# A fourth group of block products in the late FFN input pairs, with four units taken out of the ring

### What does this kernel compute?

```python
def swiglu(x, w_in, w_out):
    gate, up = jnp.split(x @ w_in, 2, axis=-1)
    return (jax.nn.silu(gate) * up) @ w_out
...
h = h + 0.5 * swiglu(rmsnorm(h, ffn1_norm[l]), ffn1_w_in[l], ffn1_w_out[l])
...
h = h + 0.5 * swiglu(rmsnorm(h, ffn2_norm[l]), ffn2_w_in[l], ffn2_w_out[l])
```

### What was edited?

In the late pairs of both FFNs (j = 5 to 10) there are four groups and eight plain units: 4 x 21 + 8 x 12 = 180 matmuls. The order on TensorE is group, side unit, four times over, then four plain up units. The four side units are gate units that don't pass through the ring: SP loads each into one of two buffers `side_raw`, ScalarE writes the hi part and the negated hi part (`side_lo`), and GpSimd issues an adding DMA that reads the same 512 KB of weights again and adds them to `side_lo`. So the ring serves 12 units in such a pair instead of 16. VectorE finishes the pair before's inner chunk behind the four groups (`hidden`), where it did so behind the second, and SP sends it after the pair's last load. The gate sums are drained after the last side unit. The inputs' fourth sums are made in the first pair.

```diff
+MIXES = 4
+SIDE = 4
+LATE_RING = PAIR - SIDE
+LATE_FAST_AT = [2 * s for s in range(MIXES)]
+LATE_END = 2 * MIXES
+LATE_SIDE = [(0, MIXES + x) for x in range(SIDE)]
+LATE_PLAIN = [(1, u) for u in range(MIXES, U8)]
+LATE_SIDE_LOAD_AT = [0, 2, 7, 9]
...
 GpSimd
+            def side_parts_added(w, base):
+                for j in range(DC + 1, FJ):
+                    for x in range(SIDE):
+                        eng.wait_ge(side_split, side_number(base, j, x) + 1)
+                        eng.dma_start(side_lo[x][:].rearrange("p k n -> p (k n)"), w[PAIR * j + LATE_RING + x],
+                                      accum_op=ALU.add).then_inc(side_added[x], 16)
...
 ScalarE
+                def side_split_of(j, x):
...
+                    eng.wait_ge(side_used, side_used_by(base, j, x) - SIDE)
+                    eng.activation(side_hi[x][:], side_raw[x % 2][:], ACT.Copy)
+                    eng.activation(side_lo[x][:], side_raw[x % 2][:], ACT.Copy, scale=-1.0).then_inc(side_split, 1)
...
+                def late_pair(j, more):
+                    for s in range(MIXES):
+                        eng.wait_ge(t1_done, late_count(base, j, s) + 1)
+                        late_split(j, LATE_FAST_AT[s])
+                        late_split(j, LATE_FAST_AT[s] + 1)
+                        sums_hi(s, late_count(base, j, s))
+                        if s < 2:
+                            side_split_of(j, 2 + s)
+                        elif more:
+                            side_split_of(j + 1, s - 2)
+                    late_split(j, LATE_END)
+                    eng.wait_ge(w_used, late_unit(base, j) + LATE_END)
+                    eng.activation(copy_p1, sum_p1, ACT.Copy).then_inc(p1_copied, 1)
+                    late_split(j, LATE_END + 1)
+                    late_split(j, LATE_END + 2)
+                    eng.wait_ge(gate_added, fast_pairs[base] + j)
+                    for t in range(NT):
+                        last = eng.activation(stage[:, t], stage[:, t], ACT.Silu,
+                                              scale=rstd[:, stat(rs), t:t + 1])
+                    last.then_inc(silu_done, 1)
+                    late_split(j, LATE_END + 3)
...
 VectorE
+                def late_pair(j):
...
+                    for s in range(MIXES):
+                        p, count = LATE_FAST_AT[s], late_count(base, j, s) + 1
+                        weight_sums(s, p, count, late_loads_of(base, j, p), late_loads_of(base, j, p + 1))
+                        late_lo(p)
+                        late_lo(p + 1)
+                        sums_lo(count)
+                        if s == 0:
+                            up_drained(j - 1, late_unit(base, j))
+                    late_lo(LATE_END)
+                    hidden(j - 1, 0)
+                    hidden(j - 1, 1)
+                    late_lo(LATE_END + 1)
...
+                    eng.wait_ge(p1_copied, done)
+                    eng.tensor_tensor(shared[:, 0], sum_p6, copy_p1, ALU.add).then_inc(p6_added, 1)
+                    eng.wait_ge(p6_added, done)
+                    eng.tensor_tensor(shared[:, 1], shared[:, 0], sum_p7, ALU.subtract).then_inc(p7_added, 1)
+                    late_lo(LATE_END + 2)
+                    eng.wait_ge(side_used, side_used_by(base, j, SIDE - 1))
+                    eng.wait_ge(sent, 16 * number(TURNS, hid) + 16 * j)
+                    eng.tensor_tensor(stage[:, 0], acc[:, 0], copy_p1, ALU.add)
+                    eng.wait_ge(p7_added, done)
+                    eng.tensor_tensor(stage[:, 1], acc[:, 1], shared[:, 1], ALU.add).then_inc(gate_added, 1)
...
+                    eng.tensor_tensor(shared[:], shared[:], p5, ALU.subtract).then_inc(gate_read, 1)
+                    late_lo(LATE_END + 3)
...
 TensorE
+                with eng.Fori(DC + 1, FJ) as j:
+                    eng.wait_ge(gate_read, silus[base] + j)
+                    for s in range(MIXES):
+                        p = LATE_FAST_AT[s]
+                        fast(j, s, p, late_unit(base, j) + p, late_count(base, j, s), MIXES)
+                        late_side(j, s)
+                    for p in range(LATE_END, LATE_RING):
+                        eng.wait_ge(w_lo_done, late_unit(base, j) + p + 1)
+                        plain(*LATE_PLAIN[p - LATE_END], lambda i: ring_block(p, i), MIXES).then_inc(w_used, 1)
```

More of the change, by code:

```diff
@@ L50 @@
 GATE_END = PAIR_ORDER.index((0, U8 - 1)) + 1
-UP_START = PAIR_ORDER.index((1, FAST))
+MIXES = 4
[6 more added lines that the diff above has]
+LATE_SIDE_LOAD_AT = [0, 2, 7, 9]
 SEND_AT = 12
@@ L62 @@
 LATE_IN_TP = 3
-X_MIX_AT = [5, 7, 9]
-H3_MIX_AT = [9, 11, 13]
+X_MIX_AT = [5, 7, 9, 12]
+H3_MIX_AT = [7, 9, 11, 13]
 X_SQUARES_AT = [10, 11, 15, 15]
@@ L110 @@
 OUT_TURN_AT = [OUT_FAST_AT[1][1] + 2, OUT_FAST_AT[1][4] + 2]
+EARLY_UNITS = PAIR * (DC + 1)
 FFN1_IN = 0
-FFN1_OUT = FFN1_IN + 2 * FJ * U8
+FFN1_OUT = FFN1_IN + EARLY_UNITS + LATE_RING * (FJ - 1 - DC)
 MIX_IN = FFN1_OUT + DC * U22
@@ L119 @@
 FFN2_IN = CO + DC * U8
-FFN2_OUT = FFN2_IN + 2 * FJ * U8
+FFN2_OUT = FFN2_IN + FFN1_OUT - FFN1_IN
 UNITS = FFN2_OUT + DC * U22
@@ L317, in encoder_block @@
         with ExitStack() as region:
+            side_hi, side_lo = [], []
+            for i in range(SIDE):
+                side_hi.append(sb(f"side_hi{i}", [P, UK, CH], f32r, region))
+                side_lo.append(sb(f"side_lo{i}", [P, UK, CH], f32r, region))
+                if i == 2:
+                    sb("mixes_between", [P, 4, TOK], f32r, region)
+            side_raw = [sb(f"side_raw{b}", [P, UK, CH], f32, region) for b in range(2)]
+            last_mix_hi = sb("last_mix_hi", [P, 4, P], f32r, region)
+            last_mix_lo = sb("last_mix_lo", [P, 4, P], f32r, region)
+        with ExitStack() as region:
             qk_t = sb("qk_t", [P, 2 * HEADS_B, TOK], f32, region)
@@ L396, in encoder_block @@
         w_used = sem("w_used")
+        side_loaded = [sem(f"side_loaded{b}") for b in range(2)]
+        side_split = sem("side_split")
+        side_added = [sem(f"side_added{x}") for x in range(SIDE)]
+        side_used = sem("side_used")
         t_full = sem("t_full")
@@ L514, in encoder_block, with late_count, late_unit, side_number @@
         fast_pairs = {FFN1_IN: 0, FFN2_IN: FJ - 1}
+        late_pairs = FJ - 1 - DC
         def fast_count(base, j, s):
-            return FAST * fast_pairs[base] - FAST + s + FAST * j
-        def fast_done(base):
-            return base + PAIR * (FJ - 1) + FAST_END
+            return (FAST * DC + MIXES * late_pairs) * (fast_pairs[base] > 0) - FAST + s + FAST * j
+        def late_count(base, j, s):
+            return fast_count(base, DC + 1, s) + MIXES * (j - DC - 1)
+        def late_unit(base, j):
+            return base + EARLY_UNITS + LATE_RING * (j - DC - 1)
+        def fast_done(base):
+            return late_unit(base, FJ - 1) + LATE_END
+        def side_number(base, j, x):
+            return SIDE * late_pairs * (fast_pairs[base] > 0) + SIDE * (j - DC - 1) + x
+        def side_used_by(base, j, x):
+            return SIDE + side_number(base, j, x) + 1
+        def side_pairs(base, j):
+            return late_pairs * (fast_pairs[base] > 0) + j - DC
+        def late_loads_of(base, j, p):
+            return 16 * (slot_loads(base + EARLY_UNITS, p % RING) + p // RING
+                         + LATE_RING // RING * (j - DC - 1)) + 16
         def loads_of(base, j, p):
@@ L602, in ffn_in, with load_side @@
                     chunk(w, U8, base + U8, before=last)
[L603 to L610, removed]
+                with eng.Fori(1, DC + 1) as j:
+                    for p in range(PAIR):
+                        if p == SEND_AT:
+                            send(number(TURNS, hid) - 1 + j, stage[:], hid_done, silus[base] + j)
+                        if p == FETCH_AT:
+                            fetch(number(TURNS, hid) - 1 + j, first=base == FFN1_IN)
+                        load(w, PAIR * j + p, base + PAIR * j, p)
+                def load_side(j, x, wait=True):
+                    if wait:
+                        eng.wait_ge(side_split, side_number(base, j, x) - 1)
+                    eng.dma_start(side_raw[x % 2][:].rearrange("p k n -> p (k n)"),
+                                  w[bass.ds(PAIR * j + LATE_RING + x, 1)].rearrange("a p n -> p (a n)")
+                                  ).then_inc(side_loaded[x % 2], 16)
+                def late_pair(j, more):
+                    for p in range(LATE_RING):
+                        if p in LATE_SIDE_LOAD_AT:
+                            i = LATE_SIDE_LOAD_AT.index(p)
+                            if i < 2:
+                                load_side(j, 2 + i)
+                            elif more:
+                                load_side(j + 1, i - 2)
+                        load(w, PAIR * j + p, late_unit(base, j), p)
+                    send(number(TURNS, hid) - 1 + j, stage[:], hid_done, silus[base] + j)
+                load_side(DC + 1, 0, base != FFN1_IN)
```

(135 more changed lines are left out.)

### Where does the old version spend its time?

The page is one execution under the profiler, slowest core; times in us unless marked ns, Lnnn a source line. Parts: engine busy times, 40 slices in busy tenths (PEclk is TensorE's granted clock), DMA queues, the critical chain, the costliest instruction groups (busy, mean ns, idle before and its releaser), DMA issues.

```text
span 2091.0 us, 26502 instructions
## 1 busy us (share of the span) xinstructions
PE 2082.4 (100%) x9333; PEld 1730.2 (83%) x9333; DVE 1688.7 (81%) x1897; ACT 1144.1 (55%) x1311; POOL 38.3 (2%) x50
## 2 busy tenths in 40 slices
PE   9999999999999999999999999999999999999998
PEld 8888888888888888888888888888888888888887
DVE  7999999889998676566565656569999899989986
ACT  7555555555555565456544555455555555555554
POOL 0000000000000040000000000000000000000000
PEclk9999999999999999999999999999999999999999
DMA  8777666678777877875588766686767666689664
GB/s 290 227 234 237 214 214 217 218 230 270 228 239 230 276 229 215 249 213 186 173 285 244 234 208 186 186 257 205 231 217 231 229 202 212 219 263 282 199 202 161
DMA packets 185329, 472.51 MB, mean 226 GB/s; under 512 B 17056, under 2 KB 67616, under 8 KB 185120
## 3 DMA queue, kind: packets, MB, share of 16 engines
q1 hardware_dynamic: 183088, 464.11, 70.6%
q0 software_dynamic: 1728, 6.82, 1.0%
q10 hardware_dynamic: 432, 0.53, 0.1%
HBM read 443.60 MB, written 27.79 MB: 225 GB/s over the span
## 4 chain that ended last, share of the span: by engine, by line
PE 99%; issue 0%; ACT 0%; DVE 0%; ACTq 0%; POOLq 0%; DVEq 0%; POOL 0%
PE acc L2174 12%; PE acc L2176 12%; PE acc L2177 12%; PE acc L2197 11%; PE acc L2199 11%; PE acc L2198 11%; PE acc L2267 6%; PE acc L2266 6%; PE acc L2265 6%; PE aux L2197 1%; PE aux L2198 1%; PE aux L2199 1%; PE tp L2199 1%; PE tp L2197 1%; PE tp L2198 1%; PE acc L2391 1%
## 5 line engine op out<-in xcount | busy, mean ns | idle before, releaser
L819 ACT ACTIVATE w_hi<-raw 128x1024 fp32r<-128x1024 f32 x765 | 800.5, 1057 | 749.5 <-PE acc L2177 287.3
L1331 DVE TENSOR_TENSOR w_lo<-raw,w_hi 128x1024 fp32r<-128x1024 f32 x765 | 925.9, 1223 | 298.7 <-ACT w_hi L819 294.8
L2174 PE MATMUL acc<-w_hi,a_hi 128*128 128x512 f32 x616 | 239.9, 389 | 0.0
L2176 PE MATMUL acc<-w_lo,a_hi 128*128 128x512 f32 x616 | 239.7, 389 | 0.0
L2177 PE MATMUL acc<-w_hi,a_lo 128*128 128x512 f32 x616 | 239.7, 389 | 0.0
L2197 PE MATMUL acc<-w_hi,a_hi 128*128 128x512 f32 x460 | 178.9, 389 | 0.0
L2198 PE MATMUL acc<-w_lo,a_hi 128*128 128x512 f32 x460 | 178.9, 389 | 0.0
L2199 PE MATMUL acc<-w_hi,a_lo 128*128 128x512 f32 x460 | 178.9, 389 | 0.0
L2197 PE MATMUL acc<-w_hi,b_hi 128*128 128x512 f32 x460 | 178.9, 389 | 0.0
L2198 PE MATMUL acc<-w_lo,b_hi 128*128 128x512 f32 x460 | 178.9, 389 | 0.0
L2199 PE MATMUL acc<-w_hi,b_lo 128*128 128x512 f32 x460 | 178.9, 389 | 0.0
(11 more groups left out here) (358 smaller groups left out, 3217.3 us busy)
## 6 DMA issues: line engine op xcount, KB each, us to landing
raw<-in_ffn_w_in SPq DMA_DIRECT2D x349, 512.0 KB, 4.2
raw<-in_ffn_w_out SPq DMA_DIRECT2D x176, 512.0 KB, 4.3
raw<-in_w_mix_in SPq DMA_DIRECT2D x80, 512.0 KB, 4.3
raw<-in_w_ckv SPq DMA_DIRECT2D x64, 512.0 KB, 4.3
memq<-bounce SPq DMA_DIRECT2D x196, 128.0 KB, 4.4
bounce<-stage SPq DMA_DIRECT2D x35, 512.0 KB, 5.1
raw<-in_w_mix_out SPq DMA_DIRECT2D x32, 512.0 KB, 4.3
raw<-in_w_cq SPq DMA_DIRECT2D x32, 512.0 KB, 4.3
```

The costliest lines, as they stand in the source:

```text
L819: eng.activation(w_hi[:, u % RING], raw[:, u % RING], ACT.Copy).then_inc(w_hi_done, 1)
L1331: eng.tensor_tensor(w_lo[:, u % RING], raw[:, u % RING], w_hi[:, u % RING].bitcast(f32), ALU.subtract).then_inc(w_lo_done, 1)
L2174: eng.matmul(dst, x_hi[:, rows], w_hi[:, slot, i], start=start and i == 0, stop=False)
L2176: eng.matmul(dst, x_hi[:, rows], w_lo[:, slot, i], start=False, stop=False)
```

### How long did it take before?

| | before |
|---|---|
| time, median of 3 runs | 2092.45 us (2092.16 to 2094.15) |
| the profiled execution: time, span | 2092.97 us, 2091.0 us |
| TensorE (PE) busy | 2082.4 us, 100% of the span |
| VectorE (DVE) busy | 1688.7 us, 81% |
| ScalarE (ACT) busy | 1144.1 us, 55% |
| GpSimd (POOL) busy | 38.3 us, 2% |
| granted TensorE clock | full in every slice |
| DMA, mean rate | 226 GB/s |
| chain that ended last | PE 99% |

### Did it help?

Change in run time: +2.1%.

| | before | after |
|---|---|---|
| median of 4 runs | 2092.9 us (2092.16 to 2094.15) | 2137.7 us (2136.34 to 2138.78) |
| ratio to before | | 1.0213, interval 1.0195 to 1.0231 |
| span of the profiled execution | 2091.0 us | 2135.8 us |
| TensorE matmuls | 9333 | 9297 |
| HBM read | 443.60 MB | 468.77 MB |

The account below looks back on a forecast made before the run. The prediction took TensorE to bound the late pairs, with VectorE close behind. From 2092.45 us it took 8.2 us for fewer matmuls and added 12 x 0.7 us of stalls: about 2092.5, predicted as 2092 us, range 2085.5 to 2099.

Parts of the forecast that it names:

- The count of matmuls: In twelve late pairs, three matmuls fewer each: 0.68 us per pair, 8.2 us in all off TensorE's time.
- The first late pair of each FFN: Passage from ordinary to late pairs: no term of its own; all twelve late pairs were counted alike, 0.7 us stall each.
- The round from the fourth group's end to the next pair: From 27.2 us into a late pair to the next pair's second group: about 22.9 us, ending 50.1 us in.
- a stall of 0.7 us per pair: TensorE wants the second group's t_lo_part 49.4 us in, gets it at 50.1; this gives back the 0.68 us saved.
- after it come the copy and the two sums, 2.2 us; w_lo 1.2: First steps after a late pair's fourth group: copy and two sums 2.2 us, then one w_lo 1.2 us.
- The adding DMAs: In late pairs, the side units' adding DMAs were expected to do nothing beyond making a queue heavier.
- no side unit comes late for its use: In late pairs, side units have some 17 us between their split and their use.
- The prediction's way to the slow side: Adding DMAs make the inner chunk's send late; VectorE waits before the gate sums, 1.3 us stall per pair: 2100 us.
- The inputs' fourth sums: The prediction gave no term for these sums.
- The sum: Whole kernel: 2092.45 - 8.2 + 12 x 0.7 = about 2092.5 us.

### Why was the prediction wrong?

The prediction was 2092 us, in a range of 2085.5 to 2099, and the kernel took 2137.7. Main cause: two places where an engine's list puts work that is needed soon behind a wait that ends late. With the side loads moved behind four ring loads the kernel took 2118.0 us (19.7 less), with ScalarE's `w_hi` of the tenth ring unit moved ahead of the copy 2119.8 us (17.9 less), with both 2104.6 us (33.1 of the 44.8 us lost). Another 13.1 us went when, on top of both, the adding DMAs were left out: 2091.5 us. Left out alone, they gave 5.2 us. The parts don't add up singly: in the kernel as changed VectorE came too late to wait for the send of the inner chunk, and with both orders put right it waited 7.4 us for it.

- **The count of matmuls, 0.68 us less per late pair: right.** 9297 matmuls ran for 9333, and with the stalls taken away a late pair took 41.0 us, for 41.5 before.
- **The first late pair of each FFN: missed altogether, a term put at nothing.** The prediction took the pairs as alike and summed twelve of them; it had no term for the change from ordinary to late pairs. There SP's list held the ring's loads behind a side load that waited for ScalarE to finish the pair before. TensorE stood still 9.4 us and then ran at half clock, which lost 12.1 and 11.7 us in the two FFNs; with the side loads moved behind four ring loads 2.3 and 1.9 us were left. The diff had what was needed: the side load comes ahead of load 0 and waits for a split that ScalarE makes only behind its loop over the ordinary pairs.
- **The round from the fourth group's end to the next pair, "about 22.9 us": wrong for this kernel.** It was said to leave TensorE a stall of 0.7 us per pair, at the second group. (Its terms add up to 23.0.) The step that failed is "after it come the copy and the two sums, 2.2 us; w_lo 1.2". Two `w_lo` and a `w_hi` stood there, since ScalarE's list has the copy ahead of `w_hi` of the tenth unit and VectorE's has that unit's `w_lo` ahead of the sums. The first sum began 2.7 us after the copy's start, not some 0.7, and the stall was 2.1 us per pair, not 0.7, nearly all of it already at the next pair's first group (0.44 and 1.37 us in one pair). With ScalarE's two entries exchanged alone the later pairs lost 0.8 us on average. With the side loads moved and the adding DMAs left out as well, the round was 22.25 us from the copy's start and the stall about 0.2 us: the rest of the round was sized right, to some half a microsecond.
- **The adding DMAs, "nothing beyond a heavier queue": wrong in size, and felt in full only when the other stalls are gone.** They cost 5.2 us in the kernel as changed, in the two long gaps, and 13.1 us with both orders put right, through the send that lands late and the first loads of the late pairs. That no side unit comes late for its use held: TensorE waited for none. The prediction's way to the slow side (VectorE waits for the send) is real once both orders are right, with 0.4 to 2.1 us at a time, but in the changed kernel it isn't what costs: VectorE gets there later still.
- **The inputs' fourth sums: no term.** TensorE starts late by 2.0 us in the first ordinary pair of the second FFN, behind these sums on VectorE; before it didn't. No run leaves the sums out, so this cause stays open.
- **The sum.** 2.1 us times ten pairs, 24 us at the two first late pairs and some 7 us of smaller new waits (those 2.0 us among them), less 8.2 us, make 44 us of the 44.8.

The predicted 2092 us was met in the end by a kernel with both orders put right and no adding DMAs, 2091.5 us. That isn't the kernel of the change, and the agreement says nothing for the steps that failed.

### What carries over to other kernels?

For each wait on the path, read the lists of all engines together and ask what stands behind the wait in the same list: a load that waits for another engine's late step holds up every load behind it, free slots or not (here such a wait took 9.8 us). Do this once for the steady loop and once for each passage into it, since the passage has other neighbours. Where VectorE is as busy as TensorE, an entry of ScalarE's list in the wrong place by one can cost its own time and that of the operation that waits for it, in every turn of the loop: here one entry put 2.0 us more on the round, and TensorE lost 2.1 us per pair instead of 0.8.

### What did the runs show of the hardware?

An adding DMA kept the DMA engines busy about twice as long per byte as a plain load. Queues of the kernel after (packets, MB, share of 16 engines over the span):

```profile
q1 hardware_dynamic: 183088, 464.11, 68.2%
q0 software_dynamic: 8640, 31.99, 7.9%
```

Before, the second had 6.82 MB and 1.0%. The 48 adding DMAs are the 25.17 MB in between, for 7.9% of 2135.8 less 1.0% of 2091.0, or 147.8 us of all 16 engines: 5.9 us per MB, against 68.2% of 2135.8 / 464.11 = 3.1 us per MB on the plain queue. In the late pairs alone (250 to 450 us), where both queues are busy, it is 28.1% of 200 us for 9.54 MB, 5.9 us per MB, against 58.5% for 41.45 MB, 2.8. Their landing, and that of the side loads (median us, kernel after):

```profile
side_raw<-in_ffn_w_in SPq DMA_DIRECT2D x48, 512.0 KB, 5.7
side_lo<-in_ffn_w_in POOLq DMA_DIRECT2D x48, 512.0 KB, 7.4
```

The ring's loads in the late pairs took 5.1 us to land with the adding DMAs, 3.7 us without, and 4.2 us in the kernel before. The Trainium skill, page "DMA: Bandwidth & Descriptors", section "SWDGE vs HWDGE vs iDMA", says that adding during a transfer is open only to DMAs issued from GpSimd; the trace has these 48 on GpSimd's queue, and no run here tried another.

The clock fell to the lower level, 1.2 GHz, during the 9.4 us in which TensorE started nothing, and stayed there for some 10 us, of which TensorE worked the second half. The Trainium skill, page "TensorE: Matmul & The Clock Gate", section "Part 1: The HAM clock gate (the "warmup" mystery)", says that there are only these two levels and that an idle engine is set to the lower; the trace agrees, with 0.50 and 1.00. In the late pairs' short stalls (1.4 us at most) the granted clock stayed at 1.00.
